# Attention and expert layer on eight cores: K projected by token groups inside the input stage, and 63 expert weight units copied to bfloat16 ahead of the expert stage

## What was changed

1. **The input stage and K are one.** Tiles 0 to 3 are normalised and transposed; then K runs by token groups: group n takes head n % 4 and the 512 tokens (n // 4) % 4, and behind each of the groups 0 to 11 stand the transposes of tile 4 + n. The transposes go to PSUM banks 6 and 7, 8 blocks each, and ScalarE copies the first half of every tile, VectorE the second.
2. **The input norm** is Exp(-0.5 * Ln(mean + eps)) on ScalarE in place of square root and reciprocal.
3. **Loads at the start.** Three buffers `xs`; SP issues x tile 0 ahead of `g1B`, and the small constants behind tile 2. GpSimd holds dense unit 1 until tile 7 is normalised and unit 2 until tile 13 is.
4. **Copies.** A DRAM tensor `wb` takes 63 expert units as bfloat16: of each expert from 2 on units 1 and 3, of experts 9, 17 and 25 unit 5 too. 53 copies are issued from GpSimd's queue between the dense units, most behind a wait for a matmul count (the table `copies`); the last 10 stand behind expert 0's loads with no wait ahead. Expert 2's first load waits for all. The expert stage loads these 63 units from `wb`.

```diff
+CONV = [(ex, j) for ex in range(2, 32) for j in ((1, 3, 5) if ex % 8 == 1 else (1, 3))]
...
+    wb_d = nc.dram_tensor("wb", [len(CONV), 128, 4096], BF16, kind="Internal").ap()
...
+        copies = {
+            2: [(s_qk, 14)],
+            3: [(s_qk, v) for v in (18, 21, 24, 27, 30)],
+            4: [(s_vmm, v) for v in (1, 5, 9, 12)],
+            5: [(s_vmm, v) for v in (18, 21, 24, 27)],
+            6: [(s_f, 1), (s_qk, 33), (s_qk, 35), (s_qk, 37)],
+            7: [(s_qk, v) for v in (42, 44, 46)],
+            8: [(s_O, 1 + 16 * v) for v in range(11)],
+            10: [(s_vp, v) for v in (1, 2, 3, 4, 5)],
+            24: [(s_o, 9)],
+            25: [(s_o, 17)],
+        }
+        for u in range(12, 22):
+            copies[u] = [dense[u - 3]] * (1 + (u % 3 == 0))
...
             for u in range(ND):
+                if u == 1:
+                    e.wait_ge(s_xn, 8)
+                if u == 2:
+                    e.wait_ge(s_xn, 14)
...
+                for s_, v in copies.get(u, []):
+                    e.wait_ge(s_, v)
+                    e.dma_start(out=wb_d[done], in_=wx_d[CONV[done][0], CONV[done][1]]).then_inc(s_cv, 16)
+                    done += 1
             for ex in range(NEXP):
+                if ex == 2:
+                    e.wait_ge(s_cv, 16 * len(CONV))
...
-                        e.dma_start(out=dst[:, q * 2048:(q + 1) * 2048], in_=wx_d[ex, j][:, q * 2048:(q + 1) * 2048]).then_inc(s_w8[w8slot(j)], 16)
+                        src = wb_d[CONV.index((ex, j))] if (ex, j) in CONV else wx_d[ex, j]
+                        e.dma_start(out=dst[:, q * 2048:(q + 1) * 2048], in_=src[:, q * 2048:(q + 1) * 2048]).then_inc(s_w8[w8slot(j)], 16)
+                if ex == 0:
+                    while done < len(CONV):
+                        e.dma_start(out=wb_d[done], in_=wx_d[CONV[done][0], CONV[done][1]]).then_inc(s_cv, 16)
+                        done += 1
...
+            def stats(i):
+                e.wait_ge(s_xs[i % 3], 16 * (i // 3 + 1))
+                e.activation(out=junk, in_=xs[i % 3], func=AF.Square, accum_out=ssv[:, i:i + 1]).then_inc(s_sq1, 1)
                 e.wait_ge(s_sq1, i + 1)
-                e.activation(out=rtv[:, i:i + 1], in_=ssv[:, i:i + 1], func=AF.Sqrt, scale=1.0 / 2048, bias=epsc).then_inc(s_rt1, 1)
...
+                e.activation(out=rtv[:, i:i + 1], in_=ssv[:, i:i + 1], func=AF.Ln, scale=1.0 / 2048, bias=epsc).then_inc(s_rt1, 1)
+                e.wait_ge(s_rt1, i + 1)
+                e.activation(out=rstdv[:, i:i + 1], in_=rtv[:, i:i + 1], func=AF.Exp, scale=-0.5).then_inc(s_rc1, 1)
...
             for m in range(32):
-                qk_act(m, m % 4)
+                if m < 12:
+                    if m < 10:
+                        stats(m + 6)
+                    if m:
+                        qk_act(m - 1, (m - 1) % 4)
+                    hT_act(m + 4)
+                else:
+                    qk_act(m - 1, (m - 1) % 4)
```

More of the change, by code:

```diff
@@ L111, in build @@
         Vv = cv(A3, 16 * 8 * 260, BF16).rearrange("p (i h n) -> p i h n", i=16, h=8)
[L112 to L115, removed]
+        g1B = cv(TR + 8 * KB, 8 * KB)
+        xs = [cv(A3 + i * 8 * KB, 8 * KB) for i in range(3)]
+        xn = [cv(A3 + 24 * KB + i * 4 * KB, 4 * KB, BF16) for i in range(2)]
+        junk = cv(TR + 16 * KB, 4 * KB, BF16)
         tsq = [cv(TR + i * KB, KB, BF16) for i in range(2)]
@@ L347, in tensor_program, with tr_x @@
             e.wait_ge(s_cdve, 1)
-            for i in range(16):
-                sl = i % 2
+            def tr_x(i):
                 e.wait_ge(s_xn, i + 1)
[L351 to L356, removed]
+                for half, s_hT in enumerate((s_hTa, s_hTd)):
+                    if i:
+                        e.wait_ge(s_hT, i)
+                    pst = ps[:, 6 + half, :].bitcast(BF16).rearrange("p (k n) -> p k n", n=128)
+                    for k in range(8):
+                        t = e.transpose(pst[:, k, :], xn[i % 2][:, (8 * half + k) * 128:(8 * half + k + 1) * 128], ident_bf)
+                    t.then_inc(s_tp1, 1)
             def sumsq(m):
@@ L362, in sumsq @@
                 e.matmul(ps[:, 4 + m % 2, :], ones_bf, tsq[m % 2], start=True, stop=True).then_inc(s_qss, 1)
+            for i in range(4):
+                tr_x(i)
             for n in range(32):
-                u = U_K + n // 16
-                w3, s_w, v = w16(u)
+                w3, s_w, v = w16(U_K + n // 16)
                 if n % 16 == 0:
                     e.wait_ge(s_w, v)
[L370 to L373, removed]
+                hh, tg = n % 4, (n // 4) % 4
+                if n < 16 and hh == 0:
+                    e.wait_ge(s_hTa, 4 * tg + 4)
+                    e.wait_ge(s_hTd, 4 * tg + 4)
+                if n >= 4:
                     e.wait_ge(s_qkd, n - 3)
-                hh, t0 = (n // 4) % 4, (n % 4) * 512
                 for k in range(16):
-                    t = e.matmul(ps[:, n % 4, :], w3[:, k, hh * 128:(hh + 1) * 128], hTs(k, t0, 512), start=(k == 0), stop=(k == 15))
+                    t = e.matmul(ps[:, n % 4, :], w3[:, k, hh * 128:(hh + 1) * 128], hTs(k, tg * 512, 512), start=(k == 0), stop=(k == 15))
                 t.then_inc(s_qk, 1)
@@ L380, in tensor_program @@
                     sumsq(n - 1)
+                if n < 12:
+                    tr_x(4 + n)
             sumsq(31)
@@ L744, in qk_act @@
                 e.activation(out=trt[u], in_=trt[u], func=AF.Exp, scale=-0.5).then_inc(s_qex, 1)
-            for m in range(32):
-                qk_act(m, m % 4)
+            stats(0)
+            stats(1)
+            for i in range(4):
+                stats(i + 2)
+                hT_act(i)
+            for m in range(32):
+                if m < 12:
[6 more added lines that the diff above has]
+                    qk_act(m - 1, (m - 1) % 4)
+            qk_act(31, 3)
             for n in range(1, 32, 2):
@@ L849, in vector_program, with xnorm, hT_dve, K_out @@
             e.wait_ge(s_g1, 16)
[L850 to L853, removed]
+            def xnorm(i):
                 e.wait_ge(s_rc1, i + 1)
                 if i >= 2:
[L856 to L860, removed]
+                    e.wait_ge(s_tp1, 2 * (i - 1))
+                e.scalar_tensor_tensor(out=xn[i % 2], in0=xs[i % 3], scalar=rstdv[:, i:i + 1], in1=g1B, op0=ALU.mult, op1=ALU.mult).then_inc(s_xn, 1)
+            def hT_dve(i):
+                e.wait_ge(s_tp1, 2 * i + 2)
+                e.tensor_copy(hTall(i)[:, 8:16, :], ps[:, 7, :].bitcast(BF16).rearrange("p (k n) -> p k n", n=128)).then_inc(s_hTd, 1)
+            def K_out(m):
+                e.wait_ge(s_qex, m + 1)
+                h, tg = 4 * (m // 16) + m % 4, (m // 4) % 4
+                e.scalar_tensor_tensor(out=KT[:, h, tg * 512:(tg + 1) * 512], in0=ps[:, m % 4, :], scalar=kg, in1=trt[m % 2], op0=ALU.mult, op1=ALU.mult).then_inc(s_qkd, 1)
+            xnorm(0)
+            for i in range(4):
+                xnorm(i + 1)
+                hT_dve(i)
             e.wait_ge(s_cst, 80)
```

45 lines of the change are left out of this document (26 added, 19 removed).

## The program it belongs to

```python
h = rms_norm(x, norm1_g);  z = h @ w_in           # D = 2048
u, v = gelu(z[:1024]), gelu(z[1024:2048])
q, k, va = z[2048:5120]                           # 8 heads of 128 each
f_logit = z[5120:5128] + b_forget;  gates = sigmoid(z[5128:] + b_gate)
q, k = rms_norm(q, q_g), rms_norm(k, k_g)         # per head
y_sgu = chunked_sgu(u, v, ...) @ w_proj_sgu
y_fox = forgetting_attention(q, k, va, f_logit) @ w_proj_fox
x = x + (g_sgu * y_sgu + g_fox * y_fox) @ w_out
h2 = rms_norm(x, norm2_g)
# router: best of 4 groups, top 2 of its 8 experts; 32 experts in all
# expert e on its tokens: (silu(X @ w_g[e]) * (X @ w_u[e])) @ w_d[e]
x = x + gated sum of the two experts' outputs
```

## The kernel as it stood

| | |
|---|---|
| median of 3 runs | 2496.98 us (2494.99 to 2679.89) |
| the profiled execution | 2495.11 us; span of its slowest core (core 1) 2493.5 us |
| spans of the eight cores | 2463.8 to 2493.5 us |
| input stage to the first K matmul | 0 to 149 us |
| K, then V | 149 to 271 us, 271 to 382 us |
| rest of the dense stages and the router | 382 to 1262 us |
| expert stage | 1262 to 2493 us |
| TensorE busy | 2022.3 us (81% of the span) |
| DMA queue 0 | 255.92 MB written, 62.5% of 16 engines' span |

### Profiler output for the unedited kernel

How to read it: one execution, slowest core, us unless ns; L and a number is a source line. 1 busy time by engine, 2 the same in 40 slices (tenths; PEclk the granted TensorE clock), 3 DMA queues, 4 the chain that set the end, 5 groups by cost and what they waited for, 6 DMA issues and landing times.

```text
span 2493.5 us, 32572 instructions; the slowest of 8 cores (2463.8 to 2493.5 us)
## 1 busy us (share of the span) xinstructions
PE 2022.3 (81%) x13120; PEld 1105.0 (44%) x13120; DVE 730.2 (29%) x1228; ACT 467.1 (19%) x695; POOL 262.7 (11%) x496
## 2 busy tenths in 40 slices
PE   1269998999879999999776867869678697776877
PEld 1234445475434444446654444535345354343442
DVE  2322102121542112213322422424234252331513
ACT  2444201693321111002100010000000001010000
POOL 1000000000001000000011121111211211121110
PEclk9999997999989999999688987879889798887978
DMA  9502222402244544582359999999999999999996
GB/s 209 152 29 35 34 34 34 68 2 68 34 68 85 85 68 68 90 219 35 51 80 171 159 168 170 159 171 162 170 168 162 170 163 172 171 159 170 164 172 197
DMA packets 77186, 296.15 MB, mean 119 GB/s; under 512 B 9456, under 2 KB 9584, under 8 KB 72688
## 3 DMA queue, kind: packets, MB, share of 16 engines
q0 software_dynamic: 70416, 255.92, 62.5%
q1 hardware_dynamic: 6624, 38.16, 4.5%
HBM read 541.54 MB, written 8.39 MB: 221 GB/s over the span
## 4 chain that ended last, share of the span: by engine, by line
PE 60%; DMA 29%; DVE 4%; issue 3%; ACT 2%; POOL 1%; DVEq 0%; SPq 0%; ACTq 0%; POOLq 0%
DMA arena<-wx 28%; PE ps L538 9%; PE ps L703 9%; PE ps L568 5%; PE ps L377 5%; PE ps L394 4%; PE ps L553 4%; PE ps L659 4%; PE ps L688 3%; PE ps L641 3%; PE ps L427 2%; PE ps L490 2%; DMA arena<-xp 2%; PE ps L462 2%; PE ps L590 1%
## 5 line engine op out<-in xcount | busy, mean ns | idle before, releaser
L659 PE MATMUL ps<-arena 128*128 128x512 bf16 x1024 | 335.9, 493 | 241.4 <-DMA arena<-wx 239.6
L319 POOL DMA_DIRECT2D arena<-wx x384 | 205.3, 545 | 1133.8 <-PE ps L659 648.9
L659 PEld LDWEIGHTS ps<-arena 128*128 128x128 bf16 x1024 | 113.7, 116 | 452.7 <-issue 392.7
L641 PE MATMUL ps<-arena 128*128 128x128 bf16 x4096 | 246.5, 222 | 0.0
L641 PEld LDWEIGHTS ps<-arena 128*128 128x128 bf16 x4096 | 239.6, 100 | 0.0
L703 PE MATMUL ps<-arena 128*128 128x512 bf16 x1024 | 222.8, 379 | 12.2 <-DVE arena L1100 11.8
L538 PE MATMUL ps<-arena 128*128 128x512 bf16 x1024 | 224.4, 382 | 2.8 <-DVE arena L970 2.8
L1106 DVE TENSOR_TENSOR arena<-arena,ps 128x1024 f32<-128x1024 f32 x128 | 156.3, 1221 | 78.6 <-PE ps L703 78.3
L308 POOL DMA_DIRECT2D arena<-wd x104 | 55.2, 555 | 1027.8 <-PE ps L377 256.9
L703 PEld LDWEIGHTS ps<-arena 128*128 128x128 bf16 x1024 | 99.1, 97 | 135.8 <-issue 39.8
L538 PEld LDWEIGHTS ps<-arena 128*128 128x128 bf16 x1024 | 100.8, 98 | 125.7 <-issue 6.7
(11 more groups left out here) (174 smaller groups left out, 1990.2 us busy)
## 6 DMA issues: line engine op xcount, KB each, us to landing
arena<-wx POOLq DMA_DIRECT2D x384, 512.0 KB, 29.1
arena<-wd POOLq DMA_DIRECT2D x104, 512.0 KB, 9.6
arena<-xo SPq DMA_DIRECT2D x16, 1024.0 KB, 8.4
arena<-xp SPq DMA_DIRECT2D x8, 1024.0 KB, 11.4
out<-arena SPq DMA_DIRECT2D x8, 1024.0 KB, 4.0
arena<-g1B SPq DMA_DIRECT2D x1, 1024.0 KB, 11.2
arena<-g2B SPq DMA_DIRECT2D x1, 1024.0 KB, 43.8
arena<-lngB SPq DMA_DIRECT2D x1, 512.0 KB, 3.8
```

The costliest lines, as they stand in the source:

```text
L319: e.dma_start(out=dst[:, q * 2048:(q + 1) * 2048], in_=wx_d[ex, j][:, q * 2048:(q + 1) * 2048]).then_inc(s_w8[w8slot(j)], 16)
L641: t = e.matmul(psG[:, cc * 128:(cc + 1) * 128], h2[:, j, c_ * 128:(c_ + 1) * 128], Sm[:, j, :], start=(j == 0), stop=(j == 7))
L659: t = e.matmul(ps[:, bank, :], XeT[ex % 2][:, c_, :], w3[:, k, :], start=(c_ == 0), stop=(c_ == 15))
```

## On the chip

Faster: a run takes 6.0% less time than it did.

The changed kernel takes 2347.47 us (median of 4, 2340.82 to 2351.95) against 2497.76 for the kernel before; the ratio is 0.940, 95% interval 0.937 to 0.943. The time lies inside the range (2245 to 2385), and above the forecast of 2308. In the profiled execution (2351.95 us, span 2350.4) the excess is 44 us of span.

The account below looks back on a forecast made before the run. TensorE was taken to bound the dense stages and weight loads the expert stage. Sum: 2493.5 - 73 (input) + 39 (last copies) - 197 (short loads) + 44 (dry time) = 2306.5 us span, plus 1.6: 2308 us; range 2245 to 2385.

Parts of the forecast that it names:

- Which regime bounds which stage: Whole kernel: TensorE bounds the dense stages with DMA engines mostly idle; weight loads bound the expert stage, 6.23 us per unit.
- Part 1: Input stage and K: K starts near 45 us, ScalarE sets steps of 6.1 us, V starts near 198; -73 us.
- ScalarE without pause: Input stage, a sign to look for: ScalarE works without pause through twelve steps of 6.1 us.
- Part 2: Dense stages: copies take 9.3 us each, written bytes counting; 53 are hidden at no cost, the last ten cost +39 us.
- rival (b): Copies take 12.5 us, each 64 KB row one long piece; hidden in dense stages, +71 at the tail; 2340 us, chance 0.12.
- rival (e): Input stage gains little and other traffic waits behind the long rows: about 70 us lost, 2378 us; chance 0.06.
- The last ten copies: Ahead of expert 1's loads: ten copies of 9.3 us are not covered and delay expert 1 by +39 us.
- (a): Copies cost only their reads, 6.2 us each, so the tail gives +8 in place of +39: 2277 us; chance 0.19.
- Part 3: Expert stage: a bfloat16 unit loads in 3.11 us in place of 6.23; 63 units give -197 us.
- rival (c): Expert stage: short units save nothing, since a load costs by its pieces, not bytes read: 2461 us; chance 0.05.
- What is given back: Expert stage: loads run dry 8.7 us behind a combine, not 2.5; seven combines cost +44 us, quads take 133 us.
- Rival (d): Copies starve the dense stages: slower than before from about 15.6 us per copy, 2644 us at 18; chance 0.03.

## Looking back

### Why the prediction was right, and the step of it that failed

**Which regime bounds which stage** was read rightly. The expert stage follows bytes over 337 GB/s, in the changed kernel (3.1 us per short unit) and in every variant; with all units short it falls on TensorE's floor.

**Part 1** was right in its mechanism: ScalarE sets the step, 6.0 us. The term of 73 us measured 68. K began 1 us late, and the steps and the last twenty groups took 157 us (46 to 203) where I had 153 (45 to 198). "ScalarE without pause" did not hold: three K groups, each the first of its 512 tokens, wait 2.6 to 2.7 us for VectorE's copy of a tile into hT and take 5.1 to 6.2 us at a granted clock of 0.55 to 0.66, while ScalarE stands for 3 to 6 us. The sum had no term for this. Steps shorter than 6.1 us, the last ones above all, which have no norm, paid most of it back.

**Part 2, "I cost 53 of the 63 at nothing", is the step that failed.** I checked the cover only for what the copies share with the dense loads, that is bytes and order in GpSimd's queue. That held: TensorE waits for no `wd`. What I did not ask is what else runs on the same DMA engines. The page counts the instruction fetches among the packets of these 16 engines (queue 8, 109 packets, 0.3% of their span), and each of TensorE's 38 stalls in attention ends 0.9 to 1.6 us behind the landing of one. And the order of the program already showed that a copy is 32 rows of 64 KB. I had used that fact for the copy's own speed in rival (b), and only in passing in rival (e) ("other traffic waits behind the long rows"). The term was +20 us and not 0, all of it in attention; with short rows it is nearly gone.

**The last ten copies**: +40 for +39 (+35 on the mean of the cores), and the copies of other sizes show that the reason given, written bytes count, was the right one. Rivals (a) and (b) fall with it. That the 337 GB/s of the expert stage is a rate under the load of all cores at once was my reading of the 427 in the earlier trace rows; every run had all eight cores at work, so none shows it.

**Part 3**: 3.1 us per short unit as assumed; rival (c), a load costs by its pieces, falls: short and long units are fetched by two DMAs each, and the long one takes 6.23 us.

**What is given back**: quads of 132.2 us for 130 to 133. Behind the seven combines queue 0 is empty for 65 us in all, where it was for 16 (slowest core of each): 7.1 us more per combine, where I had 6.2. Moving the short units away from experts 4, 8, ... made the quads 2.9 us shorter, which shows that this dry time was real and that about half of it comes back.

**The sum** of the misses is 5 (input) + 21 (attention) = 26 of the 44 us. Of the rest 5.5 lie in the seven dry stretches (49.5 us more than before for 44) and 1 in the ten copies. The remaining 11 or so I can't place, and their cause stays open: cores of one run end up to 54 us apart (2296.9 to 2350.4), though they do the same work, and the median core has 2331. Rival (d) needed copies of 15.6 us and got 9.5.

### What to carry to other kernels

When a queue of DMAs is put under a stage "because the engines are idle there", ask what else uses these engines, instruction fetches above all, whose landings ended all 38 stalls here, and keep its rows short: full engines with 4 KB packets cost attention some 3 us, the same bytes in 32 KB packets 20. A staged copy pays only if it lies in idle time: here it cost 9.5 us and saved 3.1, so that five in idle time gained 10 to 22 us and five more lost 24 to 27. And before shortening loads, look at who is fetched during a stretch in which no buffer comes free: here the bytes saved there lengthened the dry time, by 7.1 us per combine.

### What the runs showed of the hardware

- Ten copies within HBM, with all eight cores at work, took 62 us from their first packet to their last (mean of the cores) at 1.05 MB read and 1.05 written each, 92 us at 2.10 and 1.05, 123 us at 2.10 and 2.10: 336, 341 and 340 GB/s per core, read and written together. The loads of the expert stage before read 337 GB/s per core.
- Copies in rows of 64 KB made packets of 32 KB (368 of them in the changed kernel's attention on its slowest core), which kept their DMA engine for 4.7 us each (median). TensorE and ScalarE stood for no semaphore up to 5.5 us while they ran; with copies in packets of 4 KB (0.5 us each) up to 1.7 us. Each of the 38 such stalls over 1 us ended 0.9 to 1.6 us behind the landing of an instruction fetch.
- In the changed kernel, after a wait of 2.7 us, TensorE's 16 matmuls of a K group took 6.2 us at a granted clock of 0.55 (72.8 to 79.0 us); at 174.8 us, with no such wait ahead, they took 3.45 us at 1.00.
- A unit of 2.10 MB, loaded from float32 to bfloat16, took 6.23 us in the expert stage before; one of 1.05 MB, loaded from bfloat16, 3.1 us in the changed kernel, and at most 3.4 with all units short.
- In the changed kernel ScalarE loaded a table once in the input stage and K (1.28 us, at 7.3 us, ahead of the first Square) for Square, Ln, Exp and Copy. In the kernel before, with the square root, it did so twice: ahead of the first Square (at 21.2 us) and ahead of K's first Ln (at 158.2 us), 1.28 us each.
